# An encoder block on eight cores: conditioning slabs multiplied on TensorE, with another order in the opening

### Which function is being tuned?

```python
c_act = jax.nn.silu(c)
mod = (c_act @ w_ada[l] + b_ada[l])[:, None, :]             # (B, 1, 6D), D = 2048
sh1, sc1, g1, sh2, sc2, g2 = jnp.split(mod, N_MOD, axis=-1) # v = 0 .. 5
h = rmsnorm(x, norm1_g[l]) * (1.0 + sc1) + sh1              # (B, 2048, 2048)
proj = h @ w_in[l]                                          # [pool | q | k | v | g]
# pool: 4 channel groups, window mean minus token, 256x256 map, scale -> pool_out
# q, k (rotary), v: 4 heads of 256, retention in chunks of 128, both directions;
# per-head RMS norm, times silu(g) -> ret_out
mixed = jnp.concatenate([pool_out, ret_out], axis=-1) @ w_out[l]
x = x + g1 * mixed
h2 = rmsnorm(x, norm2_g[l]) * (1.0 + sc2) + sh2
ffn = (jax.nn.silu(h2 @ w_gate[l]) * (h2 @ w_up[l])) @ w_down[l]
x = x + g2 * ffn
return rmsnorm(x, final_g)
```

### Which lines change?

The vectors v = 3, 4, 2 are made like the first two: 24 slabs of 1 MB, 32 matmuls of one column each, spread over the heads, double buffered in two homes (W2, A1) and gathered in free columns of bank 3. The lanes on VectorE for them, the broadcast of the conditioning and its activation ahead of the heads go; the 16 lanes of v = 5 in the gate and up stage stay. The eight shift slabs get four homes in turn, their loads are issued in another place, and their first four products stand between the last groups of the opening. Transposes of the input stand at other places between the first groups. The shift is added to tiles 0 to 2 between the last pool groups. Pool outputs of groups 1 and 0 get four staging buffers each, in the place of padded rows that are free by then. Slabs of w_out get other homes and are loaded in the order 0 to 7.

```diff
-SHIFT_SLOT = ["W2", "A1", "KVa", "KVb", "W2", "A1", "KVa", "W2"]
-LANES = [(v, col) for v in (3, 4, 2) for col in range(KC)]
-WO_ORDER = (0, 1, 3, 2, 4, 5, 6, 7)
+SHIFT_SLOT = ["W2", "KVa", "KVb", "A1", "W2", "KVa", "KVb", "A1"]
+MODS = [(v, cb) for v in (3, 4, 2) for cb in range(8)]
+MOD_SLOT = ["W2", "A1"]
...
     def mod_jobs(self):
         for cb in range(8):
             self.mod_slab(0, cb, 3)
-            if cb != 3:
-                self.ada_load()
+            self.ada_load()
             yield
-        for i in range(len(LANES)):
-            self.add("laneA", i)
+        for v, cb in MODS:
+            self.mod_slab(v, cb, 3)
+            self.slab_load()
             yield
-            self.add("laneB", i)
-            self.lane_load()
-            yield
...
     def opening(self):
-        after = {0: (4,), 1: (5,), 2: (6, 7)}
-        after.update({m - 5: (m,) for m in range(8, NCH)})
+        after = {1: (4,), 2: (5, 6), 3: (7,), 4: (8,), 5: (9,), 6: (10, 11), 8: (12,), 9: (13,), 10: (14, 15)}
...
+            if i == 4:
+                self.ada_load()
             if i == 10:
-                for _ in range(4):
+                self.add("smallload")
+                self.prefetch(3)
+                for _ in range(3):
                     self.ada_load()
-                self.prefetch(3)
+            if i in (11, 12, 14, 15):
+                self.mod_step()
             if i == 12:
+                self.prefetch(4)
...
     def pools(self):
-        self.prefetch(4)
-        for _ in range(4):
-            self.mod_step()
...
+            for _ in range(4):
+                yield
             yield from self.pool_lin(2)
...
-                self.add("cload")
...
+            if i in (11, 13, 15):
+                self.add("shift", (i - 11) // 2)
...
-        for tt in range(4):
-            self.add("shift", tt)
-        self.add("cact")
-        for _ in range(3):
-            self.lane_load()
+        self.add("shift", 3)
+        for _ in range(2):
+            self.slab_load()
...
     def produce(self, gen, cons, rate):
-            if (self.nmod - 8) * 108 < (self.rounds - 17) * 96:
+            if (self.nmod - 8) * 88 < (self.rounds - 17) * 24:
...
-        for i in WO_ORDER:
+        for i in range(8):
             self.add("woload", i)
...
+    stg_up = {1: [ar.at(o_up[0] + i * 2048, (2, 2, 256), BF16) for i in range(4)],
+              0: [ar.at(o_up[2] + i * 2048, (2, 2, 256), BF16) for i in range(4)]}
...
-    wo = [ar.at(o_, (4096,), BF16) for o_ in (o_W[0], o_W[2], o_W[1], o_KV0 + 8192, o_CS, o_hT, o_hT + 8192, o_hT + 16384)]
+    wo = [ar.at(o_, (4096,), BF16) for o_ in (o_KV0 + 8192, o_W[0], o_W[2], o_W[1], o_CS, o_hT, o_hT + 8192, o_hT + 16384)]
...
             elif kind == "plin":    # ScalarE
-                if k >= 2:
+                if 2 <= k < 8:
                     w.wait_ge(*at("pst", k - 2))
+                elif k >= 8:
+                    w.wait_ge(*at("pooled", gi, 1))
+                so = stg[k % 2] if gi > 1 else stg_up[gi][tt]
...
             elif kind == "shift":   # ScalarE and VectorE
-                w.wait_ge(*at(*plan.pool_tile_end[t]))
+                w.wait_ge(*at("grp", plan.grp_of["p", 0, 1, t]))
...
             elif kind == "modload":  # GpSimd queue, was laneload
+                v, cb = MODS[i]
+                if i >= 2:
+                    w.wait_ge(*at("modmm", *MODS[i - 2]))
+                e.dma_start(out=slab[MOD_SLOT[i % 2]], in_=w_ada[v * 8 + cb])...
...
             elif kind == "woload":
-                if i in (0, 2):
-                    w.wait_ge(*at(*plan.slab_end["v" if i == 0 else "q", NH - 1]))
+                if i == 0:
+                    w.wait_ge(*at("omm", 2, NCH - 1))
                 elif i == 1:
-                    w.wait_ge(*at("modT", *LANES[-1]))
+                    w.wait_ge(*at(*plan.slab_end["v", NH - 1]))
+                elif i == 2:
+                    w.wait_ge(*at("modmm", *MODS[-2]))
                 elif i == 3:
-                    w.wait_ge(*at("omm", 2, NCH - 1))
+                    w.wait_ge(*at(*plan.slab_end["q", NH - 1]))
```

More of the change, by code:

```diff
@@ L151, in __init__ @@
         self.ncs = 0
-        self.nlane = 0
+        self.nslab = 0
         self.nada = 0
@@ L189, in mod_slab @@
     def mod_slab(self, v, cb, bank):
-        self.add("mod", v, cb, bank, self.bank(bank, "modT", v) if cb == 0 else None)
+        self.add("mod", v, cb, bank, self.freed[bank])
+        if cb == 7:
+            self.freed[bank] = ("modT", v)
     def ada_load(self):
@@ L195, in ada_load, with slab_load @@
             self.nada += 1
[L197 to L200, removed]
+    def slab_load(self):
+        if self.nslab < len(MODS):
+            self.add("modload", self.nslab)
+            self.nslab += 1
     def mod_jobs(self):
@@ L204, in mod_jobs @@
             self.mod_slab(0, cb, 3)
-            if cb != 3:
-                self.ada_load()
+            self.ada_load()
             yield
-        for i in range(len(LANES)):
-            self.add("laneA", i)
-            yield
-            self.add("laneB", i)
-            self.lane_load()
+        for v, cb in MODS:
+            self.mod_slab(v, cb, 3)
+            self.slab_load()
             yield
     def mod_step(self):
-        if self.nmod < 8 + 2 * len(LANES):
+        if self.nmod < 8 + len(MODS):
             next(self.jobs)
@@ L295, in opening @@
         for i, (gi, fc, t) in enumerate(groups):
[L296 to L299, removed]
             self.pool_group(gi, fc, t)
+            if i == 0:
+                self.norm_ahead(5)
             for m in after.get(i, ()):
-                if m >= 7:
-                    self.norm_ahead(m + 1)
+                if m != 6:
+                    self.norm_ahead(m + 2 if m < 6 else m + 1)
                 self.xtr(m)
@@ L334, in pools @@
                 self.mod_step()
-            if i == 3:
-                self.add("cload")
             self.pool_group(gi, fc, tt)
@@ L353, in pools @@
             self.mod_step()
-        self.pool_tile_end = dict(self.tile_end)
-        for tt in range(4):
-            self.add("shift", tt)
-        self.add("cact")
-        for _ in range(3):
-            self.lane_load()
+        self.add("shift", 3)
+        for _ in range(2):
+            self.slab_load()
     def cs_load(self):
@@ L506, in heads @@
             pos += 4
-        while self.nmod < 8 + 2 * len(LANES):
+        while self.nmod < 8 + len(MODS):
             self.mod_step()
@@ L751, in build_nc @@
     xt = [ar.at(o_, (D,), F32) for o_ in (o_KV0, o_KV0 + 8192, o_CS, o_RT)]
-    c_in = ar.at(o_KV0 + 8192, (D,), F32)
     upad = [ar.at(o_, (L,), F32) for o_ in o_up]
@@ L756, in build_nc @@
     stg = [ar.at(o_stg + i * 2048, (2, 2, 256), BF16) for i in range(2)]
+    stg_up = {1: [ar.at(o_up[0] + i * 2048, (2, 2, 256), BF16) for i in range(4)],
+              0: [ar.at(o_up[2] + i * 2048, (2, 2, 256), BF16) for i in range(4)]}
     pw = [ar.at(o_pw + i * 1024, (2, 256), BF16) for i in range(2)]
-    lane = [ar.at(o_, (2048,), BF16) for o_ in (o_W[2], o_W[2] + 4096, o_X + 8192)]
     kT = [ar.at(o_, (2, S), BF16) for o_ in (o_KV0, o_KV1)]
@@ L846, in tensor @@
                     w.wait_ge(*at(*fr))
-                sl = v256(SC1[cb] if v == 1 else slab[SHIFT_SLOT[cb]])
+                sl = v256(SC1[cb] if v == 1 else slab[SHIFT_SLOT[cb] if v == 0 else MOD_SLOT[cb % 2]])
                 for i in range(2):
+                    col = (256 + 16 * v if v > 1 else 0) + 2 * cb + i
                     for kc in range(KC):
-                        ins = e.matmul(PS[b][:, 2 * cb + i:2 * cb + i + 1], lhsT=sl[:, kc, i * 128:(i + 1) * 128], rhs=cact[:, kc:kc + 1],
+                        ins = e.matmul(PS[b][:, col:col + 1], lhsT=sl[:, kc, i * 128:(i + 1) * 128], rhs=cact[:, kc:kc + 1],
                                        start=(kc == 0), stop=(kc == KC - 1))
@@ L970, in tensor @@
                 v, banks = a
-                w.wait_ge(*at("modT", v, KC - 1))
+                if v == 2:
+                    w.wait_ge(*at("modT", 2))
+                else:
+                    w.wait_ge(*at("modT", 5, KC - 1))
                 for q_, (b, fr) in enumerate(banks):
@@ L1090, in scalar @@
                     col = gi * 2 + dc
-                    e.activation(out=stg[k % 2][:, :, dc, :], in_=PS[bk[dc]][:, :].rearrange("p (a b) -> p a b", b=256),
+                    e.activation(out=so[:, :, dc, :], in_=PS[bk[dc]][:, :].rearrange("p (a b) -> p a b", b=256),
                                  func=AF.Copy, scale=psc_sb[:, col:col + 1]).then_inc(*done("act", "plev", gi, tt, dc))
@@ L1110, in scalar @@
                 e.activation(out=o, in_=i_, func=AF.Exp).then_inc(*done("act", "tab", h, item))
[L1112 to L1115, removed]
             elif kind == "shift":
@@ L1128, in scalar @@
                     w.wait_ge(*at("omm", h - 2, NCH - 1))
-                elif h == 0:
-                    w.wait_ge(*at("cbc"))
```

(48 more changed lines are left out.)

### Where does the old version spend its time?

How to read it: one execution, slowest core, us unless ns; L and a number is a source line. 1 busy time by engine, 2 the same in 40 slices (tenths; PEclk the granted TensorE clock), 3 DMA queues, 4 the chain that set the end, 5 groups by cost and what they waited for, 6 DMA issues and landing times.

```text
span 2975.3 us, 37699 instructions; the slowest of 8 cores (2966.0 to 2975.3 us)
## 1 busy us (share of the span) xinstructions
PE 2793.1 (94%) x14736; PEld 1370.7 (46%) x14736; DVE 976.3 (33%) x1787; ACT 609.1 (20%) x1214; POOL 144.5 (5%) x272
## 2 busy tenths in 40 slices
PE   2788899999979999999999999999999999999998
PEld 1344455555544444444444444444444444444443
DVE  1465577777746662111111111111101012121222
ACT  1524243435344332100000000000010001000000
POOL 1000000000000000000000000000000000000010
PEclk9889999999999999999999999999999999999999
DMA  9784456565674659653444444444432575959473
GB/s 189 202 158 95 107 104 126 108 124 104 132 139 145 224 186 186 116 107 76 86 87 80 85 91 85 79 85 89 89 71 66 186 258 171 320 179 319 166 257 136
DMA packets 84783, 417.61 MB, mean 140 GB/s; under 512 B 10240, under 2 KB 18560, under 8 KB 46336
## 3 DMA queue, kind: packets, MB, share of 16 engines
q0 software_dynamic: 39104, 241.71, 39.9%
q1 hardware_dynamic: 45504, 173.48, 16.9%
HBM read 496.42 MB, written 91.23 MB: 198 GB/s over the span
## 4 chain that ended last, share of the span: by engine, by line
PE 84%; DVE 6%; DMA 4%; another core or an unknown queue 2%; issue 2%; ACT 2%; SPq 0%; DVEq 0%; POOL 0%; ACTq 0%; POOLq 0%
PE ps L1020 41%; PE ps L1034 19%; PE ps L832 10%; PE ps L990 7%; PE ps L904 3%; DMA arena<-w_out 1%; PE ps L1046 1%; DVE arena L1257 1%; DMA arena<-x 1%; PE ps L957 1%; DVE arena L1440 1%; DMA catT<-arena 1%; DMA arena<-w_ada 1%; DVE arena L1424 1%
## 5 line engine op out<-in xcount | busy, mean ns | idle before, releaser
L1020 PE MATMUL ps<-arena 128*128 128x512 bf16 x5632 | 1216.1, 379 | 0.8 <-ACT arena L1194 0.8
L1020 PEld LDWEIGHTS ps<-arena 128*128 128x128 bf16 x5632 | 550.9, 98 | 664.8 <-issue 1.0
L1034 PE MATMUL ps<-arena 128*128 128x512 bf16 x2640 | 570.0, 379 | 0.0
L832 PE MATMUL ps<-arena 128*128 128x512 bf16 x2048 | 473.2, 387 | 16.2 <-DMA arena<-w_in 5.8
L1537 DVE TENSOR_TENSOR arena<-ps,arena 128x512 bf16<-128x512 f32 x176 | 121.7, 692 | 1051.3 <-PE ps L1020 1028.7
L1034 PEld LDWEIGHTS ps<-arena 128*128 128x128 bf16 x2640 | 258.3, 98 | 311.5
L1236 ACT ACTIVATE arena<-ps 128x512 f32<-128x512 f32 x176 | 105.1, 597 | 1083.6 <-PE ps L1020 980.1
L832 PEld LDWEIGHTS ps<-arena 128*128 128x128 bf16 x2048 | 200.2, 100 | 247.9 <-issue 36.9
L990 PE MATMUL ps<-arena 128*128 128x512 bf16 x1024 | 232.5, 384 | 15.9 <-DMA arena<-w_out 15.9
L1563 DVE TENSOR_TENSOR arena<-ps,arena 128x512 f32<-128x512 f32 x64 | 44.0, 688 | 462.5 <-PE ps L1034 367.6
L990 PEld LDWEIGHTS ps<-arena 128*128 128x128 bf16 x1024 | 99.5, 99 | 130.2 <-issue 22.2
(11 more groups left out here) (114 smaller groups left out, 1439.9 us busy)
## 6 DMA issues: line engine op xcount, KB each, us to landing
arena<-wsc POOLq DMA_DIRECT2D x80, 1024.0 KB, 6.8
arena<-x SPq DMA_DIRECT2D x32, 1024.0 KB, 12.8
arena<-w_ada POOLq DMA_DIRECT2D x24, 1024.0 KB, 18.6
arena<-w_ada POOLq DMA_DIRECT2D x48, 512.0 KB, 6.2
arena<-w_gate POOLq DMA_DIRECT2D x22, 1024.0 KB, 13.4
arena<-w_up POOLq DMA_DIRECT2D x22, 1024.0 KB, 16.7
actd<-arena SPq DMA_DIRECT2D x88, 256.0 KB, 2.8
arena<-w_in POOLq DMA_DIRECT2D x20, 1024.0 KB, 13.1
```

What stands on the lines that cost most here:

```text
L832: ins = e.matmul(PS[b][:, :], lhsT=sl[:, kc, fc * 128:(fc + 1) * 128], rhs=hT[tt][:, kc, :], start=(kc == 0), stop=(kc == KC - 1))
L1020: ins = e.matmul(PS[gb + which][:, :].rearrange("p (a b) -> p a b", b=128), lhsT=src[:, kc, jj * 128:(jj + 1) * 128], rhs=h2T[tt][:, :, kc ...
L1034: ins = e.matmul(PS[bo + m][:, :], lhsT=ch[:, i, m * 128:(m + 1) * 128], rhs=sl[:, i, :], start=(jg == 0 and i == 0), stop=(jg == NDS - 1 ...
```

### How long did it take before?

| | before |
|---|---|
| device time, median of 3 runs (lowest to highest) | 2977.67 us (2975.91 to 2980.45) |
| profiled execution: its own time | 2976.82 us |
| its span (slowest core, first to last instruction) | 2975.3 us |
| TensorE matmul busy in the span | 2793.1 us (94%) |
| VectorE busy | 976.3 us (33%) |
| chain of work that ended last: TensorE / VectorE / DMA | 84% / 6% / 4% |
| lane halves on VectorE (L1257), 128 in all | 154.5 us, 1217 ns each |

### Did it help?

The kernel now needs 0.88% less time.

| | before | after |
|---|---|---|
| device time, median (lowest to highest) | 2976.79 us (2975.52 to 2980.45) | 2949.82 us (2947.73 to 2963.78) |
| profiled execution: its own time | 2976.82 us | 2948.99 us |
| its span (slowest core) | 2975.3 us | 2947.3 us |
| TensorE matmul busy / VectorE busy | 2793.1 / 976.3 us | 2800.3 / 858.8 us |

The ratio of the times is 0.9912, with a 95% interval of 0.9885 to 0.9939: the kernel became about 27 us faster.

What follows compares the result with a forecast made beforehand. TensorE, busy 94% of the span, was taken to bound the kernel, trading added work against short waits. Terms: 20.4 - 28 - 16 - 7 - 4 - 4 = -39 us, taken as 36: 2942 us, range 2918 to 2968.

Steps and rivals of the forecast that it cites:

- Added work on TensorE: Heads: 24 slab products at 0.85 us each, all on TensorE's path, add 20.4 us.
- Waits for VectorE and ScalarE in the heads: Heads: some 25 of 30 us of state-update and ScalarE-copy waits go, plus a few just before 400 us: 28 us.
- Staging: First head's state chain: of the 7.9 us wait on ScalarE after stores of staged pool outputs, wider staging saves 7.
- Loads of w_out: Around the heads: earlier free homes save 12 of the 15.9 us wait for w_out, plus 4 for the lower clock.
- Shift between the last pool groups: Moving the shift between groups saves its 4.1 us TensorE wait.
- Earlier loads in the opening: Of 12.3 us of waits for w_ada and w_in, earlier loads save perhaps 4; the bytes stay the same.
- The way to the other side: Slabs wait for 1 MB loads, 2 us each or 48 us; shift products stall opening: about 2990 us; slower chance 0.08.

### Why was the prediction right in direction and range, and its gain a third too large?

The prediction was 36 us faster, at 2942 us with 2918 to 2968 us as range; measured were 27 us and 2949.8 us. The main cause of the gain: VectorE was relieved of the lane products, which stood between a state update and TensorE in the heads. With these products cut to 8 elements in the old kernel and nothing else changed, the heads fell by 26.7 us. Beside it, two bunched transfers, pool outputs behind two staging buffers and slabs of w_out behind the last lanes, hold TensorE up less. From old to new the heads fell by 25.1 us and the output projection by 10.8 us. The opening gave 6.2 us back, which the prediction had with the wrong sign.

That the total came out within the range is in part luck, as errors cancelled. The forecast's terms come to 14.6 us of gain in the heads (20.4 added, 28 and 7 removed), where 25.1 were measured; to 16 us at the output projection, where 10.8 were; and to 8 us in the opening, where 6.2 were lost.

- **Added work on TensorE, +20.4 us: mis-sized.** Each of the 24 slab products did cost about 0.8 us of TensorE. But with 720 of their 768 matmuls taken out, the heads fell by only 12.7 us (8.2 to 14.7 on four cores), where the matmuls alone take 19.1 us: TensorE's idle time rose when the products left, on one core from 15.2 to 21.0 us. So part of the products stands where TensorE would have waited. The products go one matmul every 26.5 ns, with 2.54 us for 96 of them at a granted clock of 1.00, and a new block of weights for each. The Trainium skill ("TensorE: Matmul & The Clock Gate", section "Back-to-back issue gap") puts the gap between isolated matmuls of 1 to 64 columns at about 60 cycles at the full clock, some 25 ns; the trace is near that.
- **Waits for VectorE and ScalarE in the heads, -28 us with the stretch before 400 us: right in sum, half right in reason.** From 400 us on the two main ones fell from 20.7 + 9.5 to 2.4 + 3.4 us, by 24.4 us, where the prediction had 25. With the lane products of the old kernel cut short, the wait for the state update fell from 20.7 to 3.2 us: that part is shown. The wait for the ScalarE copy stayed at 8.1 us, so the length of the lanes is not what held it up; why it is 3.4 us in the changed kernel was not isolated.
- **Staging, -7 us: right in mechanism; its size against the old kernel was not measured.** With two buffers put back into the changed kernel, the heads grew by 15.3 us: TensorE stood for 13.9 us in one piece, and the granted clock between 340 and 400 us was 0.86 instead of 1.00. In the old kernel the wait was 7.9 us. The store that it hung on took 14.8 us to land there and 21.6 us with the slabs, beside which one more load of 1 MB was issued. So an estimate of what the wider stage is worth against the old kernel lies between 7.9 and 15.3 us. That may also account for part of the 4 us by which the three effects of the heads, -26.7 + 12.7 - 15.3 = -29.3 us, exceed the measured -25.1.
- **Loads of w_out, -16 us with the clock: over-sized.** The stretch fell by 10.8 us. Bunching the loads again, with nothing else changed, gave 8.2 us back and brought the waits on one core from 7.4 to 12.6 us. The prediction counted 4 us of wait as staying (15.9 less 12); 6.6 us stayed on the slowest core. There the last three loads, which wait for the last gate group, were still issued together.
- **Shift between the last pool groups, -4 us: the wait went.** The 4.1 us wait of the first v projection is not in the new trace.
- **Earlier loads in the opening, -4 us: the term that failed.** The prediction looked at the loads of shift slabs and put the new places of the transposes and norms at nothing. With the old places put back and everything else as changed, the opening and the pools took 184.0 instead of 195.7 us, and the kernel 2940 us, a ratio of 0.9866 to the old one against 0.9912. So the new places cost 11.7 us. On the core looked at, transposes that follow each other closely made TensorE wait 15.7 instead of 6.1 us for VectorE to copy them out of PSUM, and the slab loads, which stand in the queue behind a load that waits for the last transpose, were issued at 167 instead of 153 us. The rest of the new opening saved 5.5 us (189.5 to 184.0, give or take the 2.8 us by which an opening that was left alone moved), where the prediction had 8.
- **The way to the other side, each slab waiting for its load and the earlier shift products stalling the opening: the first did not occur, the second hardly.** In the heads the products waited for no load at all, and once for VectorE, 0.5 us. In the opening one product waited 10.0 us for its slab, where the old kernel waited 6.5 us; the wait was as long with the old places of the transposes (9.7 and 9.4 us on one core).

### What carries over to other kernels?

When work moves between engines, price the engine that loses it by the waits that end on it at that place, and the one that gets it by its work less the idle time that it fills: here 117 us of VectorE were worth 26.7 us, and 19 us of TensorE cost 12.7. Read every part of a reordering for what it waits for and for what is issued behind it: a few transposes placed one or two groups later, some two in a row, waited longer for VectorE, held up four loads in an in-order queue and cost 11.7 us, more than the rest of the new opening saved. And spread loads whose homes come free early ahead of those that must come last.

### What did the runs show of the hardware?

Small stores landed late where large loads ran: of the 128 KB stores of pool outputs, the median over the whole of the changed kernel lands in 3.4 us (core 1), but the eight issued between 330 and 370 us took 22.0 us, where four loads of 1 MB were issued in another queue and four of 512 KB in their own. The 16 DMA engines were busy for 0.85 of that time, against 0.58 over the heads. The Trainium skill ("DMA: Bandwidth & Descriptors", section "Issuing engines are not separate DMA queues") says that transfers started by different engines run on the same 16 DMA engines and interleave; these numbers fit that, but no run here separates it from the loads ahead in the stores' own queue.

A single idle piece of 13.9 us on TensorE, with two staging buffers in the changed kernel, went with a granted clock of 0.86 over the 60 us around it, against 1.00 without it. On that core the idle time of the heads grew by some 14 us and the heads by 16.9 us, so the stall cost more than its length.
